# The recurrent branch's convolution on 8 cores: from a chunk copied to SBUF to taps read from PSUM

## What was changed

ScalarE no longer copies a chunk: from the PSUM bank it writes the newest tap with its bias as the convolution's output, in XR (chunks 0 to 3) or xc (4 to 7). VectorE adds the three older taps, reading the bank, each at a shift of one more column; what runs past column 512 falls into three extra columns, which GpSimd has zeroed, and is kept as the carry for the next pass. VectorE adds the carry of the pass before to the first three columns. VectorE's last tap, and no longer ScalarE, frees the bank. Item `conv` is gone, the chunks no longer share buffers between pairs, the raw last three columns are copied out in the last pass alone, and the items of ORDER are placed anew (`conv` removed, `xrh`, `xr` and a few others moved). ORDER is long; slot 1 stands for its parts.

```diff
-        "up:20 usc:4 up:21 up:22 usg:4 xrh:1 xr:3 up:23 usc:5 up:24 usg:5 up:25 up:26 usc:6 up:27 usg:6 up:28 up:29 up:30 usc:7 up:31 upend usg:7 "
-        "conv:0 down:0 conv:1 cast:0 down:1 xrh:2 gate:0 lexpa:0 lexpm:0 xr:4 xr:5 cast:1 lscan:0 down:2 conv:2 gate:1 xrh:3 lexpa:1 cast:2 down:3 "
+        "up:21 up:22 usg:4 xr:3 up:23 usc:5 xrh:1 up:24 usg:5 up:25 up:26 usc:6 up:27 usg:6 up:28 up:29 up:30 usc:7 up:31 upend usg:7 down:0 cast:0 down:1 "
+        "xr:4 xr:5 cast:1 gate:0 lexpa:0 lexpm:0 lscan:0 xrh:2 down:2 gate:1 lexpa:1 cast:2 down:3 xr:6 lexpm:1 ats:0 lscan:1 xr:7 gate:2 lexpa:2 xrh:3 "
...
# ScalarE
         def xr(s, c):
             t = full("xr", s, c)
-            if c >= 4:
-                act.wait_ge(conv_ok.at(s, c // 2 - 2))
-                act.wait_ge(xhist_ok.at(s, c // 2 - 2))
-            elif s:
-                act.wait_ge(xhist_ok.at(s - 1, 3))
-            e.copy(out=XR[:, c % 4, 3:3 + TP], in_=t[:, :]).then_inc(banks.done("xr", s, c), 1)
+            p, l = mixer_of(s)
+            sm = smalls[l]
...
+            if p == NPASS - 1:
...
+                e.copy(out=convraw[:, c, :], in_=t[:, TP - 3:TP]).then_inc(xraw_ok.tick(s, c), 1)
+            e.activation(out=conv_of(c)[:, 0:TP], in_=t[:, :], func=AF.Identity, scale=sm[:, SM_CLW + 24 + c:SM_CLW + 25 + c],
+                         bias=sm[:, SM_CLB + c:SM_CLB + c + 1]).then_inc(cx_ok.tick(s, c), 1)
...
# VectorE
-        def conv(s, g):
...
-            for c in cs:
-                dve.wait_ge(banks.emptied("xr", s, c))
-                e.tensor_scalar(xc[:, c % 4, :], XR[:, c % 4, 3:3 + TP], wcol(3, c), sm[:, SM_CLB + c:SM_CLB + c + 1], ALU.mult, ALU.add).then_inc(
-                    lru_step.tick(s, c, 3), 1)
-            for k in range(3):
-                for c in cs:
-                    dve.wait_ge(lru_step.at(s, c, k - 1 if k else 3))
-                    x = e.scalar_tensor_tensor(out=xc[:, c % 4, :], in0=XR[:, c % 4, k:k + TP], scalar=wcol(k, c), in1=xc[:, c % 4, :],
-                                               op0=ALU.mult, op1=ALU.add)
...
+        def xr(s, c):
+            p, l = mixer_of(s)
+            t, y = banks.of("xr", s, c), conv_of(c)
+            dve.wait_ge(cx_ok.at(s, c))
+            dve.wait_ge(xtail_ok.at(s, c // 4))
+            for k in (2, 1, 0):
+                if k < 2:
+                    dve.wait_ge(lru_step.at(s, c, k + 1))
+                w = smalls[l][:, SM_CLW + k * 8 + c:SM_CLW + k * 8 + c + 1]
+                o = y[:, 3 - k:3 - k + TP]
+                x = e.scalar_tensor_tensor(out=o, in0=t[:, :], scalar=w, in1=o, op0=ALU.mult, op1=ALU.add)
+                if k:
+                    x.then_inc(lru_step.tick(s, c, k), 1)
+                else:
+                    x.then_inc(banks.done("xr", s, c), 1)
+            if c % 2:
+                g = c // 2
+                if p:
...
+                    e.tensor_tensor(out=convs_of(g, 0, 3), in0=convs_of(g, 0, 3), in1=convhist[l][:, 2 * g:2 * g + 2, :], op=ALU.add).then_inc(
+                        conv_ok.tick(s, g), 1)
...
# GpSimd
         def xrh(s, g):
             p, l = mixer_of(s)
-            b = (2 * g) % 4
-            pool.wait_ge(filled.at("xr", s, 2 * g + 1))
-            if g >= 2:
-                pool.wait_ge(conv_ok.at(s, g - 2))
-            if p:
-                e.tensor_copy(out=XR[:, b:b + 2, 0:3], in_=convhist[l][:, 2 * g:2 * g + 2, :]).then_inc(xh_ok.tick(s, g), 1)
...
-            e.tensor_copy(out=convhist[l][:, 2 * g:2 * g + 2, :], in_=XR[:, b:b + 2, TP:TP + 3]).then_inc(xhist_ok.tick(s, g), 1)
+            if p < NPASS - 1:
+                for ev in conv_done(s, g):
+                    pool.wait_ge(ev)
+                e.tensor_copy(out=convhist[l][:, 2 * g:2 * g + 2, :], in_=convs_of(g, TP, TP + 3)).then_inc(xhist_ok.tick(s, g), 1)
```

More of the change, by code:

```diff
@@ L363, in program @@
     vsn = keep("vsn", [64, 256], BF16)
+    convraw = keep("convraw", [128, NCH, 3])
     convhist = [keep("convhist%d" % l, [128, NCH, 3]) for l in range(DEPTH)]
@@ L411, in program @@
     cvr = mk("cvr", [128, 6, 2, TP + 2], F32, R1)
-    xc = mk("xc", [128, 4, TP], F32, R1)
-    xcb = [mk("xcb%d" % i, [128, 2, TP], BF16, R1 + off) for i, off in enumerate((8192, 22528))]
-    rr = [mk("rr%d" % i, [128, 2, TP], F32, R1 + off) for i, off in enumerate((10240, 24832, RA - R1 + 24576))]
-    ii = [mk("ii%d" % i, [128, 2, TP], F32, R1 + off) for i, off in enumerate((14336, 28928, RA - R1 + 28672))]
-    mm = mk("mm", [128, 2, TP], F32, R1 + 18432)
+    xc = mk("xc", [128, 4, TP + 4], F32, R1)
+    xcb = [mk("xcb%d" % i, [128, 2, TP], BF16, R1 + off) for i, off in enumerate((8256, 22592))]
+    rr = [mk("rr%d" % i, [128, 2, TP], F32, R1 + off) for i, off in enumerate((10304, 24832, RA - R1 + 24576))]
+    ii = [mk("ii%d" % i, [128, 2, TP], F32, R1 + off) for i, off in enumerate((14400, 28928, RA - R1 + 28672))]
+    mm = mk("mm", [128, 2, TP], F32, R1 + 18496)
     kTs = mk("kTs", [128, 2 * NB, 128], BF16, R1)
@@ L493, in program @@
     hist_ok = sg.sig("hist_ok")
-    xh_ok = sg.sig("xh_ok")
+    cx_ok = sg.sig("cx_ok")
+    xtail_ok = sg.sig("xtail_ok")
+    xraw_ok = sg.sig("xraw_ok")
     xhist_ok = sg.sig("xhist_ok")
@@ L656, in wide, with conv_done, conv_of, convs_of @@
         return ap.unsqueeze(2).to_broadcast([ap.shape[0], ap.shape[1], n])
+    def conv_done(s, g):
+        if mixer_of(s)[0]:
+            return (conv_ok.at(s, g),)
+        return banks.emptied("xr", s, 2 * g), banks.emptied("xr", s, 2 * g + 1)
+    def conv_of(c):
+        return (XR if c < 4 else xc)[:, c % 4, :]
+    def convs_of(g, a, b):
+        return (XR if g < 2 else xc)[:, 2 * (g % 2):2 * (g % 2) + 2, a:b]
     def taps(l, k, jj):
@@ L817, in kvv @@
             wk, wv = wtile(s, "win", l, 8), wtile(s, "win", l, 9)
+            pe.wait_ge(w_here(s, "win", l, 8))
             if p == NPASS - 1:
@@ L1208, in xr @@
             t = full("xr", s, c)
-            if c >= 4:
-                act.wait_ge(conv_ok.at(s, c // 2 - 2))
-                act.wait_ge(xhist_ok.at(s, c // 2 - 2))
-            elif s:
-                act.wait_ge(xhist_ok.at(s - 1, 3))
-            e.copy(out=XR[:, c % 4, 3:3 + TP], in_=t[:, :]).then_inc(banks.done("xr", s, c), 1)
+            p, l = mixer_of(s)
+            sm = smalls[l]
+            act.wait_ge(small_in.at())
+            act.wait_ge(const_in.at("small"))
+            if c >= 4 and ffn_of(s):
+                act.wait_ge(A_ok.at(s, 15))
+                act.wait_ge(zero_ok.at(s, 15))
+            if p == NPASS - 1:
+                if l and c == 0:
+                    act.wait_ge(pl_out.at(s - 2, "c"))
+                e.copy(out=convraw[:, c, :], in_=t[:, TP - 3:TP]).then_inc(xraw_ok.tick(s, c), 1)
+            e.activation(out=conv_of(c)[:, 0:TP], in_=t[:, :], func=AF.Identity, scale=sm[:, SM_CLW + 24 + c:SM_CLW + 25 + c],
+                         bias=sm[:, SM_CLB + c:SM_CLB + c + 1]).then_inc(cx_ok.tick(s, c), 1)
             if mixer_of(s)[0] == 0 and c % 4 == 3:
@@ L1289, in cast @@
         def cast(s, g):
-            act.wait_ge(conv_ok.at(s, g))
+            for ev in conv_done(s, g):
+                act.wait_ge(ev)
             if g >= 2:
                 act.wait_ge(filled.at("gate", s, g - 2, 1, 1))
-            e.copy(out=xcb[g % 2][:], in_=xc[:, 2 * (g % 2):2 * (g % 2) + 2, :]).then_inc(xcb_ok.tick(s, g), 1)
+            elif ffn_of(s):
+                act.wait_ge(A_ok.at(s, 15))
+                act.wait_ge(zero_ok.at(s, 15))
+            e.copy(out=xcb[g % 2][:], in_=convs_of(g, 0, TP)).then_inc(xcb_ok.tick(s, g), 1)
         def gate(s, g):
@@ L1363, in att @@
             if w < 2:
-                act.wait_ge(conv_ok.at(s, 2))
-                act.wait_ge(xhist_ok.at(s, 2))
+                act.wait_ge(lro_ok.at(s, 0))
+                if mixer_of(s)[0] < NPASS - 1:
+                    act.wait_ge(xhist_ok.at(s, 0))
             if w < 8:
@@ L1575, in usg @@
                             op=ALU.mult).then_inc(sA_ok.tick(s, pb), 1)
-        def conv(s, g):
+        def xr(s, c):
             p, l = mixer_of(s)
-            sm = smalls[l]
-            def wcol(k, c):
-                return sm[:, SM_CLW + k * 8 + c:SM_CLW + k * 8 + c + 1]
-            cs = (2 * g, 2 * g + 1)
-            dve.wait_ge(xh_ok.at(s, g))
-            if g >= 2:
-                dve.wait_ge(lro_ok.at(s, g - 2))
-                dve.wait_ge(hend_ok.at(s, g - 2))
-            elif ffn_of(s):
-                dve.wait_ge(zero_ok.at(s, 15))
-                dve.wait_ge(A_ok.at(s, 15))
-            for c in cs:
-                dve.wait_ge(banks.emptied("xr", s, c))
-                e.tensor_scalar(xc[:, c % 4, :], XR[:, c % 4, 3:3 + TP], wcol(3, c), sm[:, SM_CLB + c:SM_CLB + c + 1], ALU.mult, ALU.add).then_inc(
-                    lru_step.tick(s, c, 3), 1)
-            for k in range(3):
-                for c in cs:
-                    dve.wait_ge(lru_step.at(s, c, k - 1 if k else 3))
```

(54 more changed lines are left out.)

## What the kernel has to compute

```python
def _causal_dwconv(x, prev, w, b):              # here width 4
    xx = concatenate([prev, x], axis=1)
    y[t] = sum_k w[k] * xx[t + k] + b           # depthwise: one weight per channel and tap
    return y, xx[:, -(width - 1):]              # the last raw rows are an output

proj = h @ w_in                                 # D_MODEL 1024
xr, q, k, v, g = split(proj)
xc, conv_state = _causal_dwconv(xr, lru_conv_prev, conv_w, conv_b)
r, i = sigmoid(blockdiag(xc) ...)               # 8 blocks of 128x128 each
a = exp(-8 * r * softplus(-lam)); b = sqrt(1 - a*a) * (i * xc)
h_t = a_t * h_(t-1) + b_t                       # scan over the positions
m = (sigmoid(gA) * (h @ W_A) + sigmoid(gB) * (attention @ W_B)) @ W_out
```

## Baseline

| | |
|---|---|
| time, median of 3 runs | 2620.01 us (2619.76 to 2813.05) |
| the profiled execution | 2623.93 us, span of its slowest core (4) 2622.4 us |
| TensorE (PE) busy | 2476.3 us, 94% |
| VectorE (DVE) busy | 1831.2 us, 70% |
| ScalarE (ACT) busy | 1582.1 us, 60% |
| GpSimd (POOL) busy | 694.0 us, 26% |
| chain of waits, by engine | PE 70%, ACT 8%, DMA 7%, issue 6%, DVE 5%, POOL 3% |
| spans of the eight cores | 2592.0 to 2622.4 us, granted clock 0.985 to 0.989 |

### Profiler output for the unedited kernel

The page is one execution under the profiler, slowest core; times in us unless marked ns, Lnnn a source line. Parts: engine busy times, 40 slices in busy tenths (PEclk is TensorE's granted clock), DMA queues, the critical chain, the costliest instruction groups (busy, mean ns, idle before and its releaser), DMA issues.

```text
span 2622.4 us, 47457 instructions; the slowest of 8 cores (2592.0 to 2622.4 us)
## 1 busy us (share of the span) xinstructions
PE 2476.3 (94%) x14744; PEld 1224.5 (47%) x14744; DVE 1831.2 (70%) x3302; ACT 1582.1 (60%) x2717; POOL 694.0 (26%) x1256
## 2 busy tenths in 40 slices
PE   6799989999979999999999999999999999999997
PEld 3455445444435544444444444444444444445444
DVE  5757777558875577765887568884787658785891
ACT  5845458555674554765549555684567655594662
POOL 2312652123232165211322113211232113221230
PEclk9999999999989999999999999999999999999999
DMA  9899897999969778899998999899999999989898
GB/s 203 142 170 167 136 166 141 182 165 156 161 127 188 152 140 155 161 191 184 147 178 151 191 196 160 154 191 168 175 168 171 185 189 158 163 165 192 157 153 177
DMA packets 128004, 437.55 MB, mean 167 GB/s; under 512 B 15248, under 2 KB 23824, under 8 KB 127248
## 3 DMA queue, kind: packets, MB, share of 16 engines
q0 software_dynamic: 91584, 333.49, 77.2%
q1 hardware_dynamic: 35024, 100.06, 13.2%
q10 hardware_dynamic: 1152, 0.96, 0.1%
HBM read 729.46 MB, written 46.56 MB: 296 GB/s over the span
## 4 chain that ended last, share of the span: by engine, by line
PE 70%; ACT 8%; DMA 7%; issue 6%; DVE 5%; POOL 3%; DVEq 0%; ACTq 0%; SPq 0%; POOLq 0%
PE ps L676 65%; DMA wslot<-wup_r 3%; ACT Sb L1353 2%; DMA xin<-xp 2%; PE ps L692 1%; ACT L1067 1%; POOL cvs L1904 1%; DMA wslot<-wdn_r 1%; PE ps L906 1%; POOL tmps L1902 1%; PE ps L956 1%; PE ps L978 1%; DMA wslot<-win_r 1%; DVE Pn L1708 1%; PE ps L755 1%
## 5 line engine op out<-in xcount | busy, mean ns | idle before, releaser
L676 PE MATMUL ps<-h,wslot 128*128 128x512 bf16 x6224 | 1415.4, 381 | 28.3 <-DMA wslot<-wup_r 11.5
L676 PEld LDWEIGHTS ps<-h,wslot 128*128 128x128 bf16 x6224 | 597.2, 98 | 722.1 <-issue 54.1
L1554 DVE SCALAR_TENSOR_TENSOR cvr<-ps,smalls,cvr 128x512 f32<-128x512 f32 x1024 | 699.8, 744 | 139.2 <-ACT cvr L1235 137.8
L1235 ACT ACTIVATE cvr<-ps,smalls 128x512 f32<-128x512 f32 x512 | 395.6, 780 | 275.8 <-PE ps L676 272.7
L676 PE MATMUL ps<-A,wslot 128*128 128x512 bf16 (+2 forms) x2144 | 460.4, 373 | 16.9 <-DMA wslot<-wdn_r 7.4
L676 PEld LDWEIGHTS ps<-A,wslot 128*128 128x128 bf16 x2144 | 208.0, 99 | 254.3 <-issue 35.2
L1808 POOL DMA_DIRECT2D wslot<-wup_r x256 | 139.6, 548 | 551.0 <-PE ps L676 508.3
L1566 DVE TENSOR_TENSOR A<-cvr 128x1024 bf16<-128x1024 f32 x128 | 165.8, 1296 | 10.4 <-ACT cvr L1246 10.4
L1406 ACT ACTIVATE sgt<-ps 128x512 f32<-128x512 f32 x120 | 70.7, 595 | 147.2 <-PE ps L676 134.9
L1067 ACT ACT_TABLE_LOAD x112 | 143.7, 1283 | 9.1 <-issue 7.1
L1246 ACT ACTIVATE cvr<-cvr 128x1024 f32<-128x1024 f32 x128 | 134.7, 1053 | 20.9 <-POOL cvr L1872 15.7
(11 more groups left out here) (186 smaller groups left out, 2743.8 us busy)
## 6 DMA issues: line engine op xcount, KB each, us to landing
wslot<-wup_r POOLq DMA_DIRECT2D x256, 512.0 KB, 11.1
wslot<-win_r POOLq DMA_DIRECT2D x144, 512.0 KB, 12.8
wslot<-wdn_r POOLq DMA_DIRECT2D x128, 512.0 KB, 9.9
xspill<-mbuf SPq DMA_DIRECT2D x48, 512.0 KB, 8.3
xin<-xspill SPq DMA_DIRECT2D x46, 512.0 KB, 13.1
xin<-xp SPq DMA_DIRECT2D x32, 512.0 KB, 13.9
wslot<-wlo_r POOLq DMA_DIRECT2D x32, 512.0 KB, 8.8
wslot<-wao_r POOLq DMA_DIRECT2D x32, 512.0 KB, 10.7
```

Of the source, the lines that this page charges most:

```text
L676: r = e.matmul(out(t), lhs(k), rhs(k), start=(k == 0), stop=(k == nk - 1))
L1235: e.activation(out=cvr[:, r, vg, 0:TP], in_=t[:, :], func=AF.Identity, scale=taps(l, 2, jj), bias=tapb(l, jj)).then_inc(cv_ok.tick(s, j, v ...
L1554: x = e.scalar_tensor_tensor(out=o, in0=t[:, :], scalar=taps(l, k, jj), in1=o, op0=ALU.mult, op1=ALU.add)
```

## On the chip

The kernel now needs 0.88% more time.

| | before | after |
|---|---|---|
| time, median of 5 runs | 2621.81 us | 2642.79 us |
| ratio of the changed kernel to the kernel before | | 1.0088, 95% interval 1.0073 to 1.0103 |
| profiled execution: own time, span of its slowest core | 2623.93, 2622.4 us | 2642.79, 2641.2 us |
| TensorE, VectorE, ScalarE busy, us | 2476.3, 1831.2, 1582.1 | 2482.6, 1807.7, 1592.0 |
| granted clock, lowest and highest of the cores | 0.985, 0.989 | 0.981, 0.985 |

The kernel became slower by 0.9%, and 2609 us had been forecast.

The account below looks back on a forecast made before the run. TensorE was taken as the bound, busy 2476.3 of 2622.4 us. About 12 us off its cast waits, perhaps a few off gated-product waits, less a part taken back by later waits, summed to 11 us: 2609 us, between 2593 and 2625.

Parts of the forecast that it names:

- the held bank: Strongest way to slower: PSUM bank held about 3 us, not 0.6; some 0.4 us wait on each of 56 chunks, 2640 us.
- the sum of 11 us: Whole kernel: net saving forecast from shorter TensorE waits, after later waits (DMA, statistics) take back a part.
- The hold time: PSUM bank of a convolution chunk: held about 3 us, where ScalarE's copy freed it in 0.6.
- The saving on the path: Last matmul to cast: 3.5 us less per pair, about 12 us together off TensorE's 16.2 us of cast waits.
- VectorE lighter by 40 us: VectorE's convolution: first pass gone (33.9 us), taps 8 us less, tiny adds back; may take a few us of gated-product waits.
- ScalarE 12.7 us heavier, off the path: ScalarE, per chunk: 780 ns activation for 581 ns copy, 12.7 us more over 64, not on the path as such.

## Afterwards

### Why the prediction was wrong

**What was forecast and what came.** 2609 us was forecast, the median is 2642.79 us, a ratio of 1.0088. The main cause is that chunks 4 to 7 of the recurrent branch now pass through VectorE, in order, in the crowded stretch of down projection, scans and scores. Each holds one of seven rotating PSUM banks until its three taps are added, and those taps stand ahead of scans and scores. TensorE waited 23.2 us in eleven waits for those taps, where before it waited for none; 6.9 us of them stand where it had waited 5.2 us for the statistics' squares. With the new convolution in the old order of items the kernel took 2656.6 us, a ratio of 1.0134. There, freeing these banks early by a copy took 16.1 us off the stretches of down projection and mixer, putting the taps off another 9.4 us, and 6.9 us stayed with chunks 0 to 3 and the rest of the edit. In the changed kernel itself, with its new order, two parts of the 21 us are shown: exchanging two neighbouring items in slot 4 gave back 7.7 us, and in a variant with copies for chunks 4 to 7 putting three items at the heads of slots 4 and 5 back gave 4.8 us there. The 9.2 us by which the down stretches of slots 1 to 3 grew aren't split.

**The step that failed: the held bank.** The prediction named it, as the way to the other side: a bank held some 3 us in place of 0.6 us, one wait of 0.4 us on each of 56 chunks, 2640 us. The total came out near that, but the step has no term in the sum of 11 us, and the range ends at 2625 us; no reason was given for putting it at nothing. That 2640 is near 2642.79 us is in part luck (56 x 0.4 us is 22.4, so 2642), for what the runs showed is no even toll. For the taps of 64 chunks there are twelve waits, and the longest are 6.9 and 6.5 us. Which items meet such a bank can be counted before any run: walk the order, give out the seven banks in turn, and see which item gets the chunk's bank. In slot 4 it was a down item, behind six other banks, which TensorE had taken 1.6 us after the chunk; with that item and the scores exchanged, the wait of 6.46 us was gone and the kernel took 2635.1 us, 7.7 us less.

**The hold time.** "About 3 us" was the work, 0.78 + 3 x 0.74. The bank of chunk 5 in slot 4 was held from 1400.0 to 1407.9 us, since VectorE had a product and two scans ahead of the taps. The Trainium skill, page "PSUM — Partial Sum Buffer", section "Engine vs sequencer instructions", says that the queues of ScalarE, VectorE and GpSimd are strict first in, first out; the trace agrees: ScalarE's activation of that chunk was done at 1401.8, and VectorE ran the product and the scans first, so the bank was free 6.2 us later. The Trainium skill, page "Perfetto Trace Analysis", section "Matmuls", advises rotating independent matmul groups through banks so that clearing one overlaps the next; this kernel does, but here the six other banks were taken in 1.6 us and the clearing took 7.9, and TensorE stood for 6.46 us.

**The saving on the path: mis-sized.** 3.5 us less from a pair's last matmul to its cast was to take 12 us off TensorE's 16.2 us of waits for casts, and this term carried the forecast of a faster kernel. They went to 12.8 us, so 3.4 us came. The size per pair was off too: six taps that alternate between two chunks take 4.06 us on VectorE, 0.68 us each, where the prediction charged 0.79; three taps of one chunk, each on the result of the last, take 2.46 us, 0.82 each. By these rows it is 0.58 + 1.00 + 4.06 = 5.6 before and 0.78 + 2.46 + 0.17 = 3.4 after, 2.2 us less.

**VectorE lighter by 40 us.** It is busy 23.5 us less: the pass of 33.9 us went (that is the row's busy time; 64 x 572 ns, as the prediction had it, would be 36.6, since passes overlap). The 192 taps were to be 8 us lighter, 744 ns each in place of 786. Their mean did fall, to 748 and 749 ns, but they overlap less, and they keep VectorE busy for 143.0 us in place of 137.8. Rightly, almost none of it was counted as path: TensorE's waits for the gated product, which it might have shortened by a few us, went from 7.1 to 6.5 us. The rest came back as idle time: VectorE's wait ahead of the recurrence's square rose by 56.7 us.

**ScalarE 12.7 us heavier, off the path.** The size is about right (busy +9.9 us). "Off the path" is not refuted: of VectorE's 28.5 us of idle time ahead of the taps of chunks 4 to 7 only about 4 us is a chunk waiting its turn on ScalarE. With a copy added for each of these chunks TensorE's waits for the statistics' squares rose from 28.1 to 37.1 us on the mean of the cores, but they also rose to 34.3 us where the copy replaced the longer activation, so the rise is mostly that TensorE comes sooner or the squares later for another reason. What the 0.2 us more per chunk costs, no run shows by itself.

**The new order.** The prediction gave it no term. With the new convolution it wins: 2656.6 us in the old order, 2642.8 us in the new. But it also moved a normalisation item ahead in slot 4 and two other items in slot 5; with these put back, on top of copies for chunks 4 to 7, the stretches at those heads lost 3.1 and 1.7 us.

**Stalls cost more than their length.** All waits of TensorE of over 0.3 us together rose by 16.7 us on the mean of the cores (119.9 to 136.6), and the cores' spans by 22.0 us. The lower clock goes with the rest: the time at 1.2 GHz in place of 2.4 rose from 74.8 to 92.6 us, in slot 4's down stretch the granted clock was 0.94 against 0.98, and right behind the 6.46 us wait 32 down matmuls took 9.01 us, where they take 7.07 us without it.

**What stays open.** The 6.9 us between the kernel before and the change for chunks 0 to 3 alone weren't split: the taps amid the up projection, the moved carry items and the other buffer of the copies differ together. In the new order the loss wasn't split into bank and place for slots 1 to 3: freeing the bank there left the ratio at 1.0078 and 1.0087, and putting the taps off gave 1.0112; that the new order had been arranged around taps at the chunks' places is a guess. The old convolution in the new order was tried only with 10 us of VectorE work at a bad place (2703.7 us), so what that order costs or gives with the old convolution isn't known either.

### What to carry to other kernels

Before an engine's copy out of PSUM is replaced by work straight from PSUM, count the bank's hold as the time until the reader's queue gets to it, not as the work, and walk the bank rotation to see who takes that bank next; a single such meeting cost 6 to 7 us here, and a single exchange in the order removed it. The name of what TensorE waits for isn't yet the loss: compare all waits of the same stretch before and after. Work from PSUM also ties its place in the reader's order to the producer, while work from SBUF can be put where the engine idles. Where part of a change sits in a slack stretch and part in a crowded one, try the parts apart.

### What the runs showed of the hardware

A tap (multiply-add, 128x512, f32) takes VectorE about the same with its input in PSUM (medians of 743 to 751 ns) as in SBUF (median 745 ns). From SBUF some take far longer, up to 1757 ns, so the mean there is 786 ns; none from PSUM took over 755 ns. How they follow one another matters more: two chunks that alternate take 0.68 us for each tap from SBUF (six in 4.06 us) and 0.67 us from PSUM in the up projection (eight in 5.36 us), and three taps that each wait on the one before take 0.82 us each from PSUM (2.46 us) and 0.83 us from a copy in SBUF (2.48 us).

A TensorE stall of 6.46 us came with some 8 us of lost time: slot 4's down stretch took 83.9 us in the changed kernel and 74.9, 75.7 and 76.7 us in three variants where chunks 4 to 7 were copied and the stall was gone. Part of the difference is the clock: its records show the lower of the two levels, 1.2 GHz, from 1405.2 to 1412.0 us. TensorE stood from 1401.6 to 1408.1 us, so the stretch begins within the stall and ends among the matmuls behind it; at 1.2 GHz these came every 0.43 us, at 2.4 GHz every 0.22 us.
